# Scaling softmax rows on ScalarE, and a table of numbers for how early attention work goes on TensorE

## The chip, the cores and the metric

The kernel runs as one program on one core of a Trainium2 chip. The metric is the device time of one execution in microseconds, lower is better. The core has five engines with instruction streams of their own: TensorE (PE: matrix products), VectorE (DVE), ScalarE (ACT), GpSimd (POOL) and SyncE (SP, which only issues DMAs here). Each takes its instructions strictly in the order in which they were written, and they meet through semaphores.

## The reference

Two transformer blocks run one after the other on a sequence of 1024 tokens of width 1024, all in float32.

The first block has an RMS norm, a projection to 3080 columns, attention, an output projection and a gated feed-forward part. Its attention has two kinds of heads. Four differential heads compute two softmaxes each and subtract them; eight "fox" heads add a cumulative log-forget term to the scores:

```python
p = (jax.nn.softmax(jnp.where(chunk_mask, s1, NEG), axis=-1)
     - lam * jax.nn.softmax(jnp.where(chunk_mask, s2, NEG), axis=-1))
od = jnp.einsum('bhqk,bhkd->bhqd', p.astype(dv_t.dtype), dv_t)
sf = (jnp.einsum('bhqd,bhkd->bhqk', qfb, fk_t) * scale_f
      + cqb[:, :, :, None] - cum[:, :, None, :])
pf = jax.nn.softmax(jnp.where(causal, sf, NEG), axis=-1)
of = jnp.einsum('bhqk,bhkd->bhqd', pf.astype(fv_t.dtype), fv_t)
```

The second block has two gated convolutions, a stick-breaking attention (eight heads, sigmoids and a suffix product in place of a softmax) and a squared-ReLU feed-forward part. Its attention needs no row sum and no division.

## The kernel before, in words

Activations lie transposed, features on the 128 partitions and tokens along the free dimension. Each float32 product is made of three fp32r matmuls on a high part and a low part of both factors: `mm` steps, lines L1813, L1815 and L1818, 128x512 each. The high part of a weight piece is made by ScalarE (L2439), its low part by GpSimd (L2673). The feed-forward parts consist almost wholly of such steps.

Attention runs in twelve units: a0 to a3 (one differential head each, two softmaxes), b0 to b3 (two fox heads each), c0 to c3 (two stick-breaking heads each). While one unit's attention runs, the `mm` steps that project the next unit's queries, keys and values fill TensorE between its small matmuls; beside b3 and c3 the output projection fills it. A unit goes through groups of two query tiles of 128 rows, `c` = 0 to 3, that is up to 256(c+1) keys; with two query tiles in a group the number of a tile is `i`, 0 to 7, and its rows have 128(i+1) elements. A job is one tile of one softmax:

1. `scores` on TensorE (L1891, L1892) into one or two of four PSUM banks.
2. VectorE masks the diagonal and takes the row maximum: L2094 and L2096 for a differential head, L2104 and L2106 for a fox head (this one also adds the bias and writes the row to SBUF, in `Pb`).
3. `exp` on ScalarE (L2536), with the row sum in an accumulator. It goes to `Pb`, but for the second softmax of a differential pair, which goes to `P2`.
4. `norm` on VectorE: the reciprocal of the sum (L2113), then the scaling of the row in place (L2121). For the second of a pair it is instead one more tiny product (L2117) and the sum `P2 * factor + Pb` (L2119), which closes the pair.
5. `turn` on TensorE: transposes of `Pb` (L1905) through the identity into PSUM, which ScalarE copies to `PT` as the high part (L2553) and VectorE subtracts from as the low part (L2154; L2152 in the second block).
6. `pv` on TensorE: the products of `PT` with the values (L1923, L1926).

The order of the instructions on each engine comes from a planner that runs when the program is built. `work_order` lists all steps in one sequence; `engine_lanes` splits each step into parts, one for each engine, with what each needs, gives and takes (`about`, L83, prices an instruction in ns). `lay_out` (L2916) is a list scheduler: again and again it takes, over all engines, the part that can start first by its own account; of parts that can start at the same moment it takes the one with the lowest rank. For TensorE the rank is the place of the step in the sequence, less a head start: 20 places for `scores`, `turn` and `pv`, none for `mm` (`EARLIER`, L2896). So on TensorE a ready attention part goes ahead of ready `mm` parts up to 20 places before it. For the other engines the rank comes from how late a part may start in an earlier pass. A result is taken to reach other engines a fixed time after its part ends (`LATENCY`, L2897). The order that comes out is fixed in the program; on the chip, an engine whose next instruction isn't ready waits there, whatever else would be ready.

Of the kernel before, what the change touches and what calls it, by code (L numbers as in the profile page):

```python
# [11 lines left out]
ALU = mybir.AluOpType  # L12
# [18 lines left out]
DIFF, FOX, STICK = 0, 1, 2  # L31
# [51 lines left out]
def about(engine, op, a, k):  # L83
# [11 lines left out]
    if engine == "scalar":  # L95
        return 205 + 0.833 * n
    if engine == "gpsimd":
        if op == "dma_start":
            return 900.0
        return 150 + (1.2 if op == "tensor_scalar" else 2.4) * n  # L100
# [186 lines left out]
class Piece:  # L287
# [7 lines left out]
    def made(self):  # L295
        return ("w_sum", self.n) if self.kind == "sum" else (f"raw{self.v}", self.n)
# [523 lines left out]
class Attention:  # L820
    OB = 5

    def __init__(self, O, name, freed):
        self.O, self.name = O, name
        self.job = self.group = self.turned = self.bank = 0
        self.waiting = []
        self.p_given = [list(freed), list(freed)]
        self.pt_given = [list(freed), list(freed)]
        self.mix_given = list(freed)
        self.p2_given = list(freed)  # L830
        self.b_given = [list(freed), list(freed)]
        self.spills = {}
        self.held = self.direct = self.last_row = None

    def scores(self, u, a, i):
# [11 lines left out]
        self.job += 1  # L847
        return j

# [6 lines left out]
    def soft1(self, j):  # L856
# [3 lines left out]
        else:  # L860
# [3 lines left out]
                   slot=[("p", (self.name, j["no"] - 6))] if j["no"] >= 6 else [])  # L864
# [4 lines left out]
    def soft2(self, j):  # L869
# [5 lines left out]
        else:  # L875
            second = u.kind == DIFF and j["a"] == 1
            O.step("norm", j=j, second=second)
# [3 lines left out]
    def group_steps(self, g, u, a, c, jobs, slot, last):  # L881
# [13 lines left out]
        for kp in range(c + 1):  # L895
# [3 lines left out]
            O.step("turn", u=u, g=g, kp=kp, c=c, slot=slot, p=[("p", j["key"]) for j in jobs], tb=tb, given=given, x=x, pt=list(self.pt_given[x]))  # L899
# [1049 lines left out]
def vector_program(e, w, sg, T, steps):  # L1949
    PS = T.PS  # L1950
    stage, sm, rstd = T.stage, T.sm, T.rstd
    for s in steps:
# [155 lines left out]
        elif kind == "norm":  # L2108
# [6 lines left out]
            if s["second"]:  # L2115
                w.wait_ge(*sg.at("lam", 0))
                e.tensor_scalar(sm[:, o + 5:o + 6], sm[:, o + 4:o + 5], T.lamc, None, ALU.mult).then_inc(*sg.up("inverse", (j["key"], 1)))  # L2117
                w.wait_ge(*sg.at("inverse", (j["key"], 1)))
                e.scalar_tensor_tensor(dst, T.P2[:, 0:n], sm[:, o + 5:o + 6], dst, ALU.mult, ALU.add).then_inc(*sg.up("p", j["key"]))  # L2119
            else:  # L2120
                e.tensor_scalar(dst, dst, sm[:, o + 4:o + 5], None, ALU.mult).then_inc(*sg.up("p", j["key"]))  # L2121
# [307 lines left out]
def scalar_program(e, w, sg, T, steps):  # L2429
    PS, stage, sm = T.PS, T.stage, T.sm  # L2430
    for s in steps:
# [95 lines left out]
        elif kind == "exp":  # L2527
# [4 lines left out]
            for event in s["given"] + s["slot"]:  # L2532
# [4 lines left out]
                *sg.up("exp", j["key"]))  # L2537
        elif kind == "sticks":
# [357 lines left out]
EARLIER = {("tensor", "scores"): 20, ("tensor", "turn"): 20, ("tensor", "pv"): 20}  # L2896
LATENCY = dict(sync=1800.0, tensor=250.0, vector=100.0, scalar=100.0, gpsimd=100.0)  # L2897


def engine_lanes(T, sg, steps):  # L2900

    lanes = {}
    for engine, engine_program in ENGINES:
        lanes[engine] = {}
        for place, s in enumerate(steps):
            part = Part(place + s.get("later", 0) - EARLIER.get((engine, s["kind"]), 0), s)
# [217 lines left out]
```

## Time and profile before

| | us |
|---|---|
| median of 3 runs | 2392.83 (2390.09 to 2394.86) |
| profiled execution, its own time | 2385.94 |
| its span in the profile | 2384.1 |

| engine | busy us | share of the span |
|---|---|---|
| TensorE matmuls (PE) | 2339.3 | 98% |
| TensorE weight loads (PEld) | 1940.6 | 81% |
| VectorE (DVE) | 1889.7 | 79% |
| GpSimd (POOL) | 1085.8 | 46% |
| ScalarE (ACT) | 1068.1 | 45% |

The first block's attention lies at about 70 to 570 us of the span, the second block's at about 1400 to 1750 us. A matmul is drawn with its whole passage through the array (0.39 us for 512 columns), while the next one starts 0.23 us after it, so that a short wait can lie inside a busy stretch of PE. The weight load of a matmul shows the wait too, and shows more of it.

### The profile page before, as it was taken

How to read it: one execution, taken by the hardware profiler on the slowest of the kernel's cores; microseconds unless marked ns; L12 is line 12 of the kernel's file. 1: busy time of each engine (PE TensorE's matmuls, PEld its weight loads, DVE VectorE, ACT ScalarE, POOL GpSimd, SP SyncE). 2: the span in 40 equal slices, each digit the busy share in tenths (PEclk: the TensorE clock that was granted, in tenths of full speed). 3: DMA queues.
4: the chain of work that ended last, by engine and by line, in shares of the span. 5: the costliest groups of instructions: out<-in, count | busy, mean ns of one | idle time of the engine just before them, and what ended most of it. 6: DMA issues, size and time to landing. Idle time of an engine off the chain costs nothing.

```text
span 2384.1 us, 31607 instructions
## 1 busy us (share of the span) xinstructions
PE 2339.3 (98%) x11178; PEld 1940.6 (81%) x11178; DVE 1889.7 (79%) x2633; ACT 1068.1 (45%) x1842; POOL 1085.8 (46%) x762
## 2 busy tenths in 40 slices
PE   9999999999999999999999999999999999999998
PEld 7778888878788888888887878887878888888887
DVE  6778878783777998889967966778297898999986
ACT  6444556552533333353444436555163333544433
POOL 4745432311534664445543552431253465555553
PEclk9999999999999999999999999999999999999998
DMA  4312322242122323264513862223223444745522
GB/s 155 85 54 71 98 80 63 82 123 80 45 81 86 109 92 111 89 212 124 181 58 112 193 150 63 62 61 108 86 84 111 152 152 165 237 155 155 181 85 106
DMA packets 229979, 267.94 MB, mean 112 GB/s; under 512 B 18456, under 2 KB 139832, under 8 KB 229696
## 3 DMA queue, kind: packets, MB, share of 16 engines
q1 hardware_dynamic: 226224, 253.62, 34.0%
q0 software_dynamic: 3168, 11.54, 2.6%
q8 instruction: 90, 1.47, 0.3%
q10 hardware_dynamic: 432, 0.79, 0.1%
q14 instruction: 65, 0.53, 0.1%
HBM read 175.11 MB, written 60.34 MB: 99 GB/s over the span
## 4 chain that ended last, share of the span: by engine, by line
PE 89%; DVE 6%; ACT 1%; issue 1%; DMA 1%; POOL 1%; SPq 0%; POOLq 0%; DVEq 0%; ACTq 0%
PE PS L1813 25%; PE PS L1818 25%; PE PS L1815 25%; PE PS L1905 3%; PE PS L1923 2%; PE PS L1926 2%; PE PS L1891 2%; PE PS L1892 2%; DVE sm L2096 1%; DVE R L2270 1%; DVE Pb L2121 1%; DMA stage<-scr_mix 1%; DVE Pb L2119 0%; PE PS L1871 0%; DVE X L2318 0%
## 5 line engine op out<-in xcount | busy, mean ns | idle before, releaser
L1813 PE MATMUL PS<-R,wh 128*128 128x512 f32 x2872 | 1135.8, 395 | 5.4 <-DVE stage L2076 1.5
L1818 PE MATMUL PS<-R,wh 128*128 128x512 f32 x2872 | 1121.7, 391 | 3.6 <-DVE R L2266 2.0
L2673 POOL TENSOR_TENSOR lows<-values,wh 128x512 fp32r<-128x512 f32 (+1 forms) x486 | 694.4, 1434 | 905.4 <-ACT wh L2439 744.8
L1815 PE MATMUL PS<-R,lows 128*128 128x512 f32 x2564 | 1000.4, 390 | 0.1
L1818 PEld LDWEIGHTS PS<-R,wh 128*128 128x128 f32 x2872 | 539.6, 188 | 123.1 <-DVE R L2266 3.8
L1813 PEld LDWEIGHTS PS<-R,wh 128*128 128x128 f32 x2872 | 540.0, 188 | 115.6 <-DVE X L2318 3.2
L2439 ACT ACTIVATE wh<-values 128x512 fp32r<-128x512 f32 (+2 forms) x487 | 301.9, 620 | 644.4 <-PE PS L1818 638.7
L1815 PEld LDWEIGHTS PS<-R,lows 128*128 128x128 f32 x2564 | 482.3, 188 | 93.7 <-issue 3.1
L2318 DVE TENSOR_TENSOR X<-PS,X 128x1024 f32<-128x1024 f32 x154 | 187.2, 1216 | 23.7 <-PE PS L1818 22.9
L2673 POOL TENSOR_TENSOR late_r<-late,wh 128x512 fp32r<-128x512 f32 x77 | 108.2, 1406 | 121.1 <-DVE values L2215 54.5
L2553 ACT ACTIVATE PT<-PS 128x512 fp32r<-128x512 f32 (+1 forms) x200 | 108.6, 553 | 111.4 <-PE PS L1905 101.5
L1815 PE MATMUL PS<-R,late_r 128*128 128x512 f32 x308 | 119.8, 389 | 0.0
L1891 PE MATMUL PS<-R 128*128 128x512 f32 (+2 forms) x288 | 104.8, 367 | 12.5 <-ACT Pb L2536 3.8
L1905 PE MATMUL PS<-ident,Pb 128*128 128x128 f32 x720 | 106.2, 273 | 5.0 <-DVE Pb L2119 1.7
L2131 DVE TENSOR_TENSOR_SCAN Pb<-TABF,steps 128x128 f32<-128x128 f32 (+3 forms) x64 | 93.3, 1465 | 19.7 <-ACT TABF L2545 10.5
L2307 DVE TENSOR_TENSOR R1f<-R1f 128x512 f32<-128x512 f32 x88 | 95.5, 1115 | 12.8 <-ACT R1f L2628 11.9
L2221 DVE TENSOR_TENSOR stage<-PS,stage 128x512 f32<-128x512 f32 x140 | 94.3, 681 | 13.2 <-PE PS L1818 11.5
L1905 PEld LDWEIGHTS PS<-ident,Pb 128*128 128x128 f32 x720 | 85.4, 141 | 21.9 <-issue 4.8
L1892 PE MATMUL PS<-R 128*128 128x512 f32 (+2 forms) x288 | 97.2, 348 | 0.0
L1923 PE MATMUL PS<-PT,R 128*128 128x256 f32 x480 | 90.8, 285 | 4.6 <-DVE mix L2165 2.6
L1923 PEld LDWEIGHTS PS<-PT,R 128*128 128x128 f32 x480 | 79.2, 191 | 16.6 <-issue 6.4
L2439 ACT ACTIVATE wh<-late 128x512 fp32r<-128x512 f32 x77 | 48.5, 630 | 94.1 <-PE PS L1818 94.1
(269 smaller groups left out, 2920.6 us busy)
## 6 DMA issues: line engine op xcount, KB each, us to landing
scr_hid<-R1f SPq DMA_DIRECT2D x160, 256.0 KB, 2.7
values<-w_in_dram SPq DMA_DIRECT2D x88, 256.0 KB, 2.9
R1f<-scr_hid SPq DMA_DIRECT2D x88, 256.0 KB, 3.8
R0f<-scr_hid SPq DMA_DIRECT2D x86, 256.0 KB, 3.7
values<-w_ff_dram SPq DMA_DIRECT2D x60, 256.0 KB, 3.0
values<-w_ff_dram SPq DMA_DIRECT2D x100, 128.0 KB, 2.4
R<-R SPq DMA_DIRECT2D x96, 128.0 KB, 2.3
X<-X POOLq DMA_DIRECT2D x22, 512.0 KB, 5.8
```

The lines of the kernel that those rows point to most:

```text
L1813: e.matmul(PS[:, b, :], wh, high, start=s["start"], stop=False, skip_group_check=on)
L1815: e.matmul(PS[:, b, :], wl, high, start=False, stop=False, skip_group_check=on)
L1818: m = e.matmul(PS[:, b, :], wh, low, start=False, stop=s["stop"], skip_group_check=on)
L1891: e.matmul(S2[:, k0:k1], q, u.KH[:, a, k0:k1], start=True, stop=False)
L1892: m = e.matmul(S2[:, k0:k1], q, u.KL[:, a, k0:k1], start=False, stop=True)
L1905: m = e.transpose(PS[:, s["tb"], at:at + 128], T.Pb[:, s["slot"], par, 128 * kt:128 * kt + 128], T.ident[:, :])
L1923: e.matmul(o, lhs, T.PT[:, x, 0, kk], start=s["first"] and n == 0, stop=False)
L2307: e.tensor_tensor(T.hid_sum(a), one, other, op).then_inc(*sg.up("block", ("sum", *key)))
L2318: e.tensor_tensor(x, T.PS[:, s["b"]:s["b"] + 2, :], x, ALU.add).then_inc(*sg.up("block", s["key"]))
L2439: e.activation(T.wh[:, piece.h, 0:m], T.wv[piece.v][:, 0:m], ACT.Copy).then_inc(*sg.up("w_hi", piece.n))
L2553: e.activation(T.PT[:, s["x"], 0, 0:m], PS[:, s["tb"], 0:m], ACT.Copy, bias=bias).then_inc(*sg.up("pt_hi", key))
L2673: e.tensor_tensor(T.wl[piece.v][:, 0:m], T.wv[piece.v][:, 0:m], T.wh[:, piece.h, 0:m].bitcast(F), ALU.subtract).then_inc(*sg.up("w_lo", pi ...
```

## The change

Three things change.

**Scaling.** The row of a softmax that isn't the second of a pair is scaled by ScalarE (an ACTIVATE with function Copy and the reciprocal as its scale) instead of VectorE's L2121. The reciprocal stays on VectorE. These are 96 rows: 32 first rows of the differential pairs and 64 rows of the fox heads. `Attention.made` names the event that says that a row is ready, for the turns and for the reuse of the small columns six jobs later. VectorE's L2119 now waits for ScalarE's scaled first row.

**Head starts.** The single number 20 is replaced by a table, `AHEAD`: for each unit, three rows (`scores`, `turn`, `pv`) of four numbers, one for each group c.

**The planner's prices.** ScalarE's fixed part goes from 205 to 125 ns, and the time until its result is seen from 100 to 180 ns. GpSimd's price goes from 150 + 2.4n to 200 + 2.45n.

```diff
     if engine == "scalar":
-        return 205 + 0.833 * n
+        return 125 + 0.833 * n
...
-        return 150 + (1.2 if op == "tensor_scalar" else 2.4) * n
+        return 200 + (1.2 if op == "tensor_scalar" else 2.45) * n
...
+        self.past.append(self.made(j))
         return j
+
+    def made(self, j):
+        second = j["u"].kind == DIFF and j["a"] == 1
+        return ("exp", ("row", j["key"])) if j["u"].kind != STICK and not second else ("p", j["key"])
...
-                   slot=[("p", (self.name, j["no"] - 6))] if j["no"] >= 6 else [])
+                   slot=[self.past[j["no"] - 6]] if j["no"] >= 6 else [])
...
+            if second:
+                O.step("norm", j=j, second=True, first=(self.name, j["no"] - 1))
+            else:
+                O.step("norm", j=j, second=False)
...
@@ vector_program, kind "norm" @@
+                w.wait_ge(*sg.at("exp", ("row", s["first"])))
                 e.scalar_tensor_tensor(dst, T.P2[:, 0:n], sm[:, o + 5:o + 6], dst, ALU.mult, ALU.add).then_inc(*sg.up("p", j["key"]))
-            else:
-                e.tensor_scalar(dst, dst, sm[:, o + 4:o + 5], None, ALU.mult).then_inc(*sg.up("p", j["key"]))
...
@@ scalar_program @@
+        elif kind == "norm" and not s["second"]:
+            j = s["j"]
+            n, o = j["n"], j["o"]
+            dst = T.Pb[:, j["slot"], j["i"] % 2, 0:n]
+            w.wait_ge(*sg.at("inverse", j["key"]))
+            w.wait_ge(*sg.at("exp", j["key"]))
+            e.activation(dst, dst, ACT.Copy, scale=sm[:, o + 4:o + 5]).then_inc(*sg.up("exp", ("row", j["key"])))
...
-EARLIER = {("tensor", "scores"): 20, ("tensor", "turn"): 20, ("tensor", "pv"): 20}
-LATENCY = dict(sync=1800.0, tensor=250.0, vector=100.0, scalar=100.0, gpsimd=100.0)
+AHEAD = dict(
+    a0=((120, 20, 30, 14,), (80, 30, 25, 5,), (60, 25, 25, 5,)),
+    a1=((13, 45, 80, 15,), (25, 35, 15, 15,), (12, 36, 40, 10,)),
+    a2=((55, 58, 60, 100,), (20, 20, 20, 60,), (15, 30, 80, 10,)),
+    a3=((39, 0, 17, 40,), (31, 30, 8, 28,), (15, -15, 10, 15,)),
+    b0=((12, 5, 20, 15,), (25, 80, 20, 25,), (20, 10, -8, -4,)),
+    b1=((10, 42, -15, 15,), (80, 80, 27, 80,), (9, 65, 7, 10,)),
+    b2=((59, 10, -40, 18,), (-5, 0, 0, 0,), (5, 20, 5, 5,)),
+    b3=((-13, -20, 30, -13,), (60, 10, 9, 10,), (15, -20, 35, 25,)),
+    c0=((7, -10, 78, 10,), (68, 65, 170, 155,), (70, 11, 27, 20,)),
+    c1=((15, 0, -8, -6,), (40, -4, 20, 20,), (75, 115, -15, -15,)),
+    c2=((20, 15, 10, 20,), (12, 8, 84, 20,), (5, 5, 5, 5,)),
+    c3=((20, 20, 20, -20,), (-14, 28, 30, 28,), (12, 20, 20, 22,)),
+)
+LATENCY = dict(sync=1800.0, tensor=250.0, vector=100.0, scalar=180.0, gpsimd=100.0)
+
+
+def ahead_of(s):
+
+    if s["kind"] not in ("scores", "turn", "pv"):
+        return 0
+    u = s["u"] if "u" in s else s["j"]["u"]
+    by_group = AHEAD[u.name][("scores", "turn", "pv").index(s["kind"])]
+    return by_group[s["c"] if "c" in s else s["j"]["i"] // 2]
...
-            part = Part(place + s.get("later", 0) - EARLIER.get((engine, s["kind"]), 0), s)
+            part = Part(place + s.get("later", 0) - (ahead_of(s) if engine == "tensor" else 0), s)
```

## Rows read from the trace of the kernel before

**Rows 1.** The page's busy times, and its 40 slices of PE.

```profile
PE 2339.3 (98%) x11178; PEld 1940.6 (81%) x11178; DVE 1889.7 (79%) x2633; ACT 1068.1 (45%) x1842; POOL 1085.8 (46%) x762
PE   9999999999999999999999999999999999999998
```

**Rows 2.** Busy time by stretch: both attentions, then both feed-forward parts.

```profile
core 0: us, PE busy (x) PEld busy (x) DVE busy (x) ACT busy (x) POOL busy (x), PEclk, DMA share, GB/s
70.00:570.00 500.00, 479.95 (x2646) 403.73 (x2645) 392.77 (x910) 258.36 (x546) 191.41 (x148) 0.99 0.28 81
1400.00:1750.00 350.00, 340.24 (x1845) 287.87 (x1845) 230.65 (x295) 172.46 (x294) 122.37 (x78) 1.00 0.27 77
575.00:1400.00 825.00, 822.48 (x3606) 675.87 (x3606) 676.37 (x745) 327.28 (x497) 410.88 (x287) 1.00 0.39 116
1750.00:2340.00 590.00, 587.93 (x2584) 484.07 (x2583) 519.06 (x583) 252.16 (x425) 309.03 (x210) 1.00 0.46 149
```

**Rows 3.** Waits of PEld, 70 to 570 us: us, times, longest.

```profile
PEld PS L1891 <- ACT Pb L2536: 6.0, 6, 3.0
PEld PS L1891 <- DVE sm L2106: 4.2, 7, 1.4
PEld PS L1905 <- issue: 3.8, 8, 0.9
PEld PS L1923 <- issue: 3.8, 4, 1.9
PEld PS L1891 <- ACT P L2536: 3.3, 2, 2.1
PEld PS L1905 <- DVE Pb L2119: 2.5, 3, 0.9
...
PEld PS L1905 <- DVE Pb L2121: 2.3, 4, 0.9
```

**Rows 4.** The same for 1400 to 1750 us, the longest two.

```profile
PEld PS L1891 <- ACT TABF L2545: 3.2, 4, 1.6
PEld PS L1923 <- issue: 2.6, 4, 1.9
```

**Rows 5.** Timeline, two of the longest waits: start, us, engine, line.

```profile
119.87 0.45 PE L1891 MATMUL PS<-R 128*128 128x384 f32 x1 [1.55 <-ACT Pb L2536]
...
158.34 0.50 PE L1891 MATMUL PS<-R 128*128 128x512 f32 x1 [2.21 <-ACT Pb L2536]
```

**Rows 6.** Busy time by stretch, as Rows 2, around three falls of the clock.

```profile
121.50:126.50 5.00, 5.00 (x22) 3.98 (x20) 3.55 (x14) 2.10 (x6) 0.00 (x0) 0.66 0.00 0
159.00:164.00 5.00, 5.00 (x26) 4.68 (x25) 3.77 (x9) 0.80 (x3) 0.99 (x1) 0.66 0.13 28
514.00:519.00 5.00, 4.93 (x17) 3.83 (x16) 4.18 (x12) 1.30 (x3) 0.00 (x0) 0.66 0.23 58
```

**Rows 7.** Groups of VectorE, 70 to 570 us: xcount, busy us, mean ns, idle before.

```profile
L2121 DVE TENSOR_SCALAR Pb<-Pb,sm 128x128 f32<-128x128 f32 (+3 forms) x96 | 67.2, 700 | 3.4
```

**Rows 8.** Timeline: a scaling on VectorE beside a GpSimd instruction.

```profile
302.37 1.29 POOL L2673 TENSOR_TENSOR lows<-values,wh 128x512 fp32r<-128x512 f32 x1 [9.59 <-ACT wh L2439]
...
302.84 0.90 DVE L2121 TENSOR_SCALAR Pb<-Pb,sm 128x128 f32<-128x128 f32 x1
...
308.39 0.35 DVE L2121 TENSOR_SCALAR Pb<-Pb,sm 128x256 f32<-128x256 f32 x1
```

**Rows 9.** Groups of ScalarE, 70 to 570 us, as Rows 7.

```profile
L2553 ACT ACTIVATE PT<-PS 128x512 fp32r<-128x512 f32 (+1 forms) x120 | 64.9, 553 | 73.7 <-PE PS L1905 71.1 <-PE PS L1926 1.8
L2536 ACT ACTIVATE Pb<-Pb,sm 128x128 f32<-128x128 f32 (+3 forms) x64 | 49.4, 773 | 10.6 <-DVE sm L2106 10.2
```

**Rows 10.** The same, shapes kept apart.

```profile
L2553 ACT ACTIVATE PT<-PS 128x512 fp32r<-128x512 f32 x72 | 41.8, 596 | 34.6 <-PE PS L1905 34.2
...
L2536 ACT ACTIVATE Pb<-Pb,sm 128x512 f32<-128x512 f32 x8 | 5.7, 715 | 2.2 <-DVE sm L2106 2.1
L2573 ACT ACTIVATE R<-stage 128x512 fp32r<-128x512 f32 x8 | 4.8, 621 | 1.5 <-DMA stage<-scr_mix 1.5
```

**Rows 11.** Timeline: one exp on ScalarE, and the read of its accumulator.

```profile
312.07 0.72 ACT L2536 ACTIVATE Pb<-Pb,sm 128x512 f32<-128x512 f32 x1 [0.70 <-DVE sm L2106]
...
312.70 0.19 ACT L2536 ACTIVATION_READ_ACCUMULATOR Pb<-Pb,sm 128x1 f32 x1
```

More of the change, by code:

```diff
@@ L831, in __init__ @@
         self.b_given = [list(freed), list(freed)]
-        self.spills = {}
+        self.spills, self.past = {}, []
         self.held = self.direct = self.last_row = None
@@ L876, in soft2 @@
             second = u.kind == DIFF and j["a"] == 1
-            O.step("norm", j=j, second=second)
+            if second:
+                O.step("norm", j=j, second=True, first=(self.name, j["no"] - 1))
+            else:
+                O.step("norm", j=j, second=False)
             if second:
@@ L898, in group_steps @@
             self.turned += 1
-            O.step("turn", u=u, g=g, kp=kp, c=c, slot=slot, p=[("p", j["key"]) for j in jobs], tb=tb, given=given, x=x, pt=list(self.pt_given[x]))
+            O.step("turn", u=u, g=g, kp=kp, c=c, slot=slot, p=[self.made(j) for j in jobs], tb=tb, given=given, x=x, pt=list(self.pt_given[x]))
             if kp == c:
```

## The prediction

> **What bounds the kernel now.** I read the page's busy times first, then the stretches, then TensorE's waits. TensorE is busy for 2339.3 of 2384.1 us, and no slice but the last falls under nine tenths [rows 1]. So the change, which takes no matmul away and adds none, can only win back what TensorE waits: 44.8 us in all. The stretches say where [rows 2]. In the two feed-forward stretches, 1415 us long, TensorE idles 2.5 + 2.1 = 4.6 us. In the first attention it idles 500 - 479.95 = 20.1 us, in the second 350 - 340.24 = 9.8 us. The remaining 10 us lie at the start and the end of the program, which the change doesn't touch. So 30 us of visible idle time is what is at stake.
>
> Two things make the true loss larger. A matmul is drawn longer than the distance to the next one, 0.39 against 0.23 us, so each wait hides up to 0.16 us; the named waits of the weight loads of the first attention show how many there are, 34 in the seven rows of [rows 3] alone, so I add about 6 us there and 4 us in the second attention. And the clock falls: after the waits of 1.55 and 2.21 us at 120 and 158 us [rows 5], and once more at 514 us, a stretch of 5 us was granted 0.66 of the clock [rows 6]. With levels of 2.4 and 1.2 GHz, 0.66 means that 0.34 x 2 x 5 = 3.4 us ran at 1.2 GHz, which loses half of that, 1.7 us, three times: 5 us. The whole loss is thus 20 + 6 + 5 = 31 us in the first attention and 10 + 4 = 14 us in the second, 45 us together.
>
> What TensorE waits for in the first attention [rows 3]: its scores wait for a bank, which an exp on ScalarE (L2536) or VectorE's pass of a fox head (L2106) still reads, 6.0 + 4.2 + 3.3 = 13.5 us. Its transposes wait for a scaled row, L2119 or L2121, 2.5 + 2.3 = 4.8 us. And 7.6 us at transposes and value products have no named releaser ("issue"); I take them for waits of the same chain where several semaphores are involved. So some 26 us, by the weight loads' account, belong to the softmax chain. The planner never places a part before it is ready by its own account if another is ready, so these are places where the chip was later than the planner's prices said. That is also true of the head starts: a large one makes a part go at the very moment at which the planner thinks it ready, where every error of a price becomes a wait; a small one leaves slack.
>
> **The change part by part.** *VectorE loses the scalings*: 96 instructions, 67.2 us busy, mean 700 ns [rows 7]. It is busy 392.8 of 500 us there [rows 2], 79%; without them 325.6, 65%. That is more than their work: at 302.84 us a scaling of only 128 elements took 0.90 us and ended at 303.74, just after the GpSimd instruction beside it (302.37 + 1.29 = 303.66), while one of 256 elements alone took 0.35 us [rows 8]. So a part of the 700 ns is waiting for GpSimd, and that goes as well. The Trainium skill (SBUF — State Buffer, "Who interferes with whom") says the same of the two engines' shared port pair, and that ScalarE never waits on it; by that rule the moved scalings cost what they cost alone. This row agrees.
>
> *ScalarE gains them.* No Copy from SBUF to SBUF with such lengths is in the trace. The rows have 128 to 1024 elements, twelve of each length. Bounds: the exp on the same rows has a mean of 773 ns [rows 9], which would make 96 x 0.773 = 74 us; a 512-element copy out of PSUM takes 596 ns [rows 10], which would make 57 us. The nearest row is the 512-element copy from SBUF, 621 ns, against 715 for the exp of the same length [rows 10]; so I take 773 - 94 = 679 ns, 65 us. ScalarE goes from 258 to 323 of 500 us, 65%: both engines are then equally loaded. The Trainium skill speaks against the move (ScalarE: Activation LUTs, "Rules for kernel authors": use VectorE, not ScalarE, for a mul). By that rule each scaled row comes later than VectorE could give it; that would take the 4.8 us of waits for scaled rows up, and it speaks for the slower case below. Here VectorE's measured mean with its waits, 700 ns, and my 679 ns are equal, so the rule changes no term of my sum.
>
> *The chain of one row*: exp, reciprocal on VectorE, scaling, transposes. The scaling's own length is the same, and one more hand-over comes in, ScalarE to VectorE to ScalarE. Its price isn't in a row of its own; it is between nothing (the turn that follows has slack) and the gap between an exp's end and what it releases. What counts is the queue: the reciprocal and the row maxima no longer stand behind a scaling of 0.7 us on VectorE, which is the engine that was 79% full; the maxima are what the exps wait for, and those hold the banks. This gives back part of the 13.5 us at the scores. In return the copies to `PT` (L2553, 120 of them, 64.9 us) and the exps stand behind scalings on ScalarE, and a scaling that waits for a late reciprocal holds them up.
>
> *VectorE's L2119* now waits for ScalarE's first row: 32 pairs. Behind it stand the subtractions L2154 and the next maxima. The first row's scaling comes one job earlier in the sequence, so most of these waits are empty; I take 0 and keep up to 32 x 0.1 = 3 us.
>
> *The planner's prices.* An exp of 512 elements occupies ScalarE for 312.07 to 312.89 us, 0.82 us, with the accumulator's read [rows 11]. The planner said 0.63 and now says 0.55, with 0.10 and now 0.18 us until the result is seen. For exps the occupation gets worse by 0.08 us, for plain copies it comes closer to 0.62 or less. The sum of both figures is the same 0.73, so orders between engines hardly shift. Zero, with 2 us to either side. The GpSimd price for 512 elements goes from 1.38 to 1.45 us and matters only to weight pieces: zero.
>
> *The head starts.* These act on the first attention (31 us) and alone on the second (14 us), where nothing is scaled. They can't win more than the loss, and each number helps or hurts only its own group. In 48 groups the places are independent, and a wait that goes from one place can come back in the next. Bounds: 14 us won in the second attention, and as much lost again as it loses now in its scores and value products, 3.2 + 2.6 = 5.8 us [rows 4]. Nearest to what is named there, I take half of these, 3 us won.
>
> **The sum.** In the first attention I let half of the chain's 26 us go, by the freer VectorE and the numbers together, 13 us. Of the three clock falls one goes, 1.7 us. ScalarE's new waits cost 3 us and L2119's none. In the second attention 3 us go, half of them hidden before. That is 13 + 2 - 3 + 3 = 15 us by the weight loads' account, which overstates what TensorE loses (its named waits sum to more than the 20.1 us of idle time); with 0.8 for that, 12 us. Against the profiled execution's own 2385.9 us that makes 2373.9; it lies 6.9 us under the median of the runs shown, which is what I compare with: 2392.8 - 12 = 2381 us. What a measurement of this kernel can tell from no change is 0.2%, 4.8 us.
>
> **The rivals.**
>
> *The bubble moves to ScalarE, slower.* ScalarE works in order. Before each copy to `PT` it now idles 73.7 / 120 = 0.61 us on average [rows 9], waiting for the transposes; a scaling takes 0.68 us. Where a scaling falls into this gap it is just too long, and where it waits for a reciprocal it is much too long. The value products and the next transposes wait for the copy. If one in six of the 120 copies comes 0.68 us late and TensorE has no ready projection at that place in its fixed order, that is 20 x 0.68 = 14 us, less the 4.8 us of waits for VectorE's scaled rows that go: +9 us, 2402 us. From one copy in twelve on (7 us) it eats the gain of VectorE's relief. For it: the gap is shorter than the scaling, and the exps' price got worse. Against it: ScalarE still idles 177 us of 500, and the planner knows of the scalings. Chance 0.14.
>
> *Nothing to be told.* The numbers and the move exchange waits. TensorE's waits come from errors of the prices, and these are no smaller than before: 2392.8 +- 4.8, say 2391. Chance 0.19. To this belongs that the head starts don't act: they decide only between parts that are ready at the same moment, and where no projection is left to choose from (late in b3 and c3) they decide nothing.
>
> *The whole chain's waits go.* The softmax chain's 26 us shrink to a quarter, all three clock falls go (5 us), and the second attention loses half of its 14 us: 0.8 x 20 + 5 + 7 = 28 us, 2365 us. For it: the numbers differ by group, so they can answer the places one by one. Chance 0.17.
>
> *As forecast*, 7 to 20 us faster: 0.50.
>
> **How the numbers follow.** Faster by over 0.2%: 0.50 + 0.17 and a little of the rest of neither side, 0.68. Within 0.2%: 0.18. Slower: 0.14. The range takes in the unknown terms of the sum (3 us for L2119, 2 for the prices, 6 for the second attention) and reaches to the fuller win above and to just beyond no change below: 2367 to 2396 us, which leaves out about a tenth at either end.
>
> **What would show it right or wrong.** In the profile after: VectorE's L2121 gone and its busy time in the first attention near 326 us; 96 new ACTIVATEs on ScalarE of some 680 ns, and ScalarE near 323 us there. TensorE's waits at the scores for exps and for L2106 down by half from 13.5 us, those for scaled rows (now by ScalarE, and L2119) not above 4.8 us; one or two falls of the clock instead of three. Idle time of TensorE near 12 us in the first attention and near 7 us in the second, nothing changed in the feed-forward parts. I am wrong if the waits for the copies to `PT` and their subtractions (L2154) grow by more than what goes at the scores, or if the feed-forward parts change, where I see nothing for the change to act on but the prices.

## The result, and the profile after

The changed kernel takes 2363.84 us (median of 4 runs, 2361.98 to 2365.70) against 2391.46 for the one before (4 runs, 2389.61 to 2394.86): ratio 0.9883, 95% interval 0.9866 to 0.9900, some 28 us faster. The forecast was 12 us (2381, range 2367 to 2396): the direction was right, the size too small by more than half, and the time lies below the range.

The page's busy times and PE slices of the changed kernel, to be set beside [rows 1]:

```profile
PE 2332.3 (99%) x11178; PEld 1938.4 (82%) x11178; DVE 1840.2 (78%) x2537; ACT 1130.2 (48%) x1937; POOL 1082.4 (46%) x762
PE   9999999999999999999999999999999999999998
```

The number of matmuls is the same; ScalarE is busy 62 us longer and VectorE 50 us less. To see where the time went, a mark is needed that lies at the same point of the work in every kernel. The sum of squares of each norm that follows an attention or a feed-forward part is such a mark: a matmul `PS<-mix,ones`. Its starts (first and last of four) in the changed kernel, at the seam after the first attention, after the first feed-forward part, and after the second attention:

```profile
L1868 PE MATMUL PS<-mix,ones x4: 592/592/697, 625.4 to 626.8; 128*128 128x512 f32 x4
...
L1868 PE MATMUL PS<-mix,ones x4: 590/592/595, 1257.8 to 1259.9; 128*128 128x512 f32 x4
...
L1868 PE MATMUL PS<-mix,ones x4: 592/592/697, 1738.7 to 1740.1; 128*128 128x512 f32 x4
```

The same in the first profile of the kernel before:

```profile
L1860 PE MATMUL PS<-mix,ones x4: 592/592/697, 645.4 to 646.8; 128*128 128x512 f32 x4
...
L1860 PE MATMUL PS<-mix,ones x4: 590/592/595, 1276.7 to 1278.8; 128*128 128x512 f32 x4
...
L1860 PE MATMUL PS<-mix,ones x4: 592/592/697, 1762.1 to 1763.5; 128*128 128x512 f32 x4
```

From mark to mark, the first stretch (with the first attention) went from 645.4 to 625.4 us, the feed-forward part from 631.3 to 632.4, the stretch of the second attention from 485.4 to 480.9, the rest from 622.0 to 624.2: 21.2 us, the difference of the two spans. Nearly all of the gain in this pair of profiles is in the first attention. That is partly luck of the pair: the changed kernel's profile has 6.8 us at the lower clock level, 1.2 GHz, in the second attention, and the first profile before has none there. A second profile of the kernel before (below) has the same 6.8 us; against it the four stretches change by -19.7, +1.1, -9.3 and +2.3 us; the spans differ by 25.6 us.

```profile
1422.00:1432.00 10.00, 10.00 (x50) 9.06 (x50) 5.87 (x12) 3.55 (x7) 0.00 (x0) 0.66 0.00 0
```

Two figures account for the two attention stretches: the sum of the weight loads' waits in them, over all rows of the view that [rows 3] are from, and half of the time at 1.2 GHz. In the first stretch the waits went from 46.6 to 31.1 us, in the second attention's from 24.0 to 16.3. A stretch less both figures is nearly the same in all twenty profiles of this document: 592 to 595 us for the first, 460 to 462 for the second attention's, while the stretches themselves run from 624 to 662 and from 478 to 490. So a microsecond less of weight loads' waits is about a microsecond less of time.

Busy time by stretch (columns as in [rows 2]; the attentions now end earlier):

```profile
70.00:550.00 480.00, 471.99 (x2642) 399.03 (x2641) 329.68 (x813) 321.05 (x641) 190.55 (x148) 1.00 0.30 84
1380.00:1730.00 350.00, 345.37 (x1863) 293.49 (x1862) 229.78 (x299) 174.32 (x296) 126.76 (x80) 0.99 0.27 77
```

TensorE idles 8.0 us in the first (20.1 before) and 4.6 us in the second (9.8). PEclk reads 1.00 in the first: none of the three falls of [rows 6] is left; the 0.99 in the second are the 6.8 us above. Waits of the weight loads there, 70 to 555 us, against [rows 3]:

```profile
PEld PS L1899 <- ACT P L2543: 4.1, 8, 0.8
PEld PS L1913 <- issue: 3.7, 9, 0.9
PEld PS L1931 <- issue: 3.5, 5, 1.9
PEld PS L1913 <- ACT Pb L2551: 2.2, 5, 1.2
...
PEld PS L1913 <- DVE Pb L2128: 0.7, 1, 0.7
```

L1899 are the scores: 4.1 us with 0.2 more in a smaller row, where it was 13.5, and no wait above 0.8 us where there were 3.0 and 2.1. L1913 are the transposes: for scaled rows they wait 2.9 us (2.2 for ScalarE's, L2551, 0.7 for L2128), where it was 4.8. The rows without a releaser hardly moved, 7.2 against 7.6. The second attention's longest two, against [rows 4]:

```profile
PEld PS L1931 <- issue: 1.7, 1, 1.7
...
PEld PS L1899 <- ACT TABF L2559: 1.0, 1, 1.0
```

ScalarE's two groups, 70 to 555 us, against [rows 9]:

```profile
L2551 ACT ACTIVATE Pb<-Pb,sm 128x128 f32<-128x128 f32 (+3 forms) x96 | 72.6, 769 | 2.5 <-DVE sm L2121 2.3
L2567 ACT ACTIVATE PT<-PS 128x512 fp32r<-128x512 f32 (+1 forms) x119 | 64.7, 553 | 50.1 <-PE PS L1913 40.8 <-PE PS L1934 8.3
```

VectorE's relief shows at the exps of the differential heads. What ScalarE idled for before the exps (waited for: us, times), in the kernel before and then in the changed one:

```profile
  DVE sm L2096: 46.2, 34
```

```profile
  DVE sm L2104: 21.6, 17
  DVE Pb L2128: 8.8, 6
```

L2096 and L2104 are the row maximum of these heads. The wait for it is halved, and is so with the scaling alone (23.5 us). The second row is a new wait: exps of second rows stand until L2128 (L2119 before) has read `P2`.

### The profile page after: what moved, and what is told of

Same layout as the page of the kernel before. It is cut to its first block, busy times and chain, and to the rows that moved or that the text cites. A ratio compares the mean times of both kernels' runs of the same rounds, so it can differ in the third digit from the quotient of the medians.

```text
span 2362.9 us, 31816 instructions
## 1 busy us (share of the span) xinstructions
PE 2332.3 (99%) x11178; PEld 1938.4 (82%) x11178; DVE 1840.2 (78%) x2537; ACT 1130.2 (48%) x1937; POOL 1082.4 (46%) x762
## 4 chain that ended last, share of the span: by engine, by line
PE 91%; DVE 3%; POOL 2%; issue 1%; ACT 1%; DMA 1%; SPq 0%; POOLq 0%; DVEq 0%; ACTq 0%
PE PS L1821 26%; PE PS L1826 26%; PE PS L1823 26%; PE PS L1913 3%; PE PS L1899 2%; PE PS L1931 2%; PE PS L1934 2%; PE PS L1900 2%; POOL mix L2752 1%; PE PS L1879 1%; PE PS L1887 0%; PE PS L1848 0%; PE PS L1868 0%; DVE R L2196 0%; PE PS L1942 0%
## 5 line engine op out<-in xcount | busy, mean ns | idle before, releaser
L2687 POOL TENSOR_TENSOR lows<-values,wh 128x512 fp32r<-128x512 f32 (+1 forms) x486 | 687.2, 1420 | 914.8 <-ACT wh L2446 755.1
L1913 PE MATMUL PS<-ident,Pb 128*128 128x128 f32 x720 | 108.5, 274 | 2.8 <-ACT Pb L2551 1.7
L2161 DVE TENSOR_TENSOR PT<-PS,PT 128x512 fp32r<-128x512 f32 (+1 forms) x120 | 75.2, 635 | 41.0 <-ACT PT L2567 39.9
L1899 PE MATMUL PS<-R 128*128 128x512 f32 (+2 forms) x288 | 103.3, 363 | 2.6 <-ACT P L2543 1.7
L1913 PEld LDWEIGHTS PS<-ident,Pb 128*128 128x128 f32 x720 | 86.2, 141 | 20.1 <-issue 4.2
```

The source lines that it names most:

```text
L1899: e.matmul(S2[:, k0:k1], q, u.KH[:, a, k0:k1], start=True, stop=False)
L1913: m = e.transpose(PS[:, s["tb"], at:at + 128], T.Pb[:, s["slot"], par, 128 * kt:128 * kt + 128], T.ident[:, :])
L2687: e.tensor_tensor(T.wl[piece.v][:, 0:m], T.wv[piece.v][:, 0:m], T.wh[:, piece.h, 0:m].bitcast(F), ALU.subtract).then_inc(*sg.up("w_lo", pi ...
```

## The experiments

All times below are medians; "against before" is the ratio of the runs to the runs of the kernel before on the same chip, with its interval. 0.001 is 2.4 us. The stretches are those from mark to mark of each profile: first attention, first feed-forward part, second attention, rest.

| kernel | us | against before | stretches of its profile, us |
|---|---|---|---|
| before, first profile | | 1 | 645.4, 631.3, 485.4, 622.0 |
| before once more | 2390.2 | 0.9996 (0.9986 to 1.0006) | 645.1, 631.3, 490.2, 621.9 |
| scaling only | 2378.5 | 0.9953 (0.9941 to 0.9966) | 633.5, 631.4, 490.0, 621.8 |
| table only | 2384.8 | 0.9982 (0.9973 to 0.9991) | 641.7, 632.7, 489.9, 621.8 |
| prices only | 2391.5 | 1.0011 (1.0002 to 1.0020) | 649.2, 632.3, 484.2, 624.0 |
| scaling + prices | 2380.1 | 0.9962 (0.9950 to 0.9975) | 631.8, 633.0, 488.0, 624.1 |
| table + prices | 2378.4 | 0.9948 (0.9936 to 0.9961) | 643.0, 632.5, 477.9, 624.1 |
| scaling + table | 2371.4 | 0.9919 (0.9905 to 0.9932) | 627.7, 631.6, 489.3, 621.2 |
| all three (the change) | 2363.8 | 0.9883 (0.9866 to 0.9900) | 625.4, 632.4, 480.9, 624.2 |
| its table in c only | 2373.3 | 0.9929 (0.9916 to 0.9941) | 632.4, 633.2, 477.6, 624.1 |
| its table in a, b only | 2371.5 | 0.9923 (0.9911 to 0.9936) | 623.6, 632.2, 489.4, 624.1 |
| head start 10 everywhere | 2380.1 | 0.9956 (0.9943 to 0.9968) | 635.1, 632.5, 483.9, 625.8 |
| table rotated | 2380.9 | 0.9962 (0.9948 to 0.9975) | 639.4, 632.5, 483.3, 624.1 |
| table + 3 | 2373.4 | 0.9932 (0.9918 to 0.9945) | 630.2, 632.6, 486.2, 624.2 |
| ScalarE's old price | 2376.0 | 0.9944 (0.9931 to 0.9956) | 630.8, 632.5, 487.5, 621.9 |
| GpSimd's old price | 2365.6 | 0.9901 (0.9888 to 0.9915) | 625.3, 633.3, 480.7, 623.9 |
| idle load on VectorE | 2368.6 | 0.9911 (0.9898 to 0.9925) | 628.6, 631.9, 482.0, 624.3 |
| second copy on ScalarE | 2400.3 | 1.0043 (1.0031 to 1.0056) | 662.1, 632.2, 479.6, 624.3 |
| product on VectorE in the chain | 2380.1 | 0.9958 (0.9946 to 0.9971) | 641.3, 632.3, 480.3, 624.1 |
| ScalarE's old price after the last seam | 2359.7 | 0.9878 (0.9863 to 0.9893) | 624.7, 632.4, 480.1, 621.4 |

**Each part alone, and in pairs.** Undone in the changed kernel: the table by returning one number from `ahead_of`, the scaling by putting back the two lines of the diff that took it off VectorE (and taking out what was added for it), the prices by their old figures. By the diff, undoing all three gives the kernel before; this was not run.

```diff
+    return 20
...
+                e.tensor_scalar(dst, dst, sm[:, o + 4:o + 5], None, ALU.mult).then_inc(*sg.up("p", j["key"]))
...
-        return 125 + 0.833 * n
+        return 205 + 0.833 * n
```

Scaling only: 

> The changed kernel with only the scaling on ScalarE: head starts of 20 everywhere and the planner's old prices. Theory A (the relief of VectorE carries the gain; the table only trims): 14 us or more faster than before, that is 2377 us or less, and VectorE's L2121 class of waits gone from the TensorE rows. Theory B (the table and the order that comes out of it carry the gain): within 7 us of before, 2385 to 2398 us. Theory C (nothing carries it alone; the table is fitted to exactly these prices and this placement of the scaling): 2385 to 2405 us, possibly slower, with new waits at the transposes for rows on ScalarE.

Table only: 

> The kernel before with only the table of head starts; the scaling stays on VectorE and the prices stay old. Theory A: 0 to 8 us faster, 2383 to 2391 us. Theory B: 14 us or more faster, 2377 us or less. Theory C: no gain or slower, 2388 to 2410 us, because the numbers were fitted to another order.

Prices only: 

> The kernel before with only the planner's three prices changed. The prediction set them at zero with 2 us to either side: 2389 to 2394 us (theories A and B). Theory C allows 5 us and more either way, since every change of a price gives another order on all engines.

Scaling and prices: 

> The changed kernel with head starts of 20 everywhere: scaling on ScalarE and new prices, no table. Theory A: within 8 us of the changed kernel, 2364 to 2372 us. Theory B: 2382 to 2392 us, all of the gain gone with the table. Theory C: anywhere from 2375 to 2400 us, but at least 10 us slower than the changed kernel.

Table and prices: 

> The changed kernel with the scaling put back on VectorE: table and new prices. So far, against before: scaling alone -11 us, table alone -4 us, prices alone +3 us, scaling with prices -9 us, all three -28 us. Theory 1 (the table fits the one order that these prices and this placement give; most of its worth is lost if either goes): -2 to -8 us, 2381 to 2387 us. Theory 2 (the table needs the prices, not the scaling, and its worth of 19 us then adds to the scaling's): -16 us or more, 2373 us or less.

Scaling and table: 

> The changed kernel with the planner's old prices: scaling on ScalarE and the table. Theory 1: the fit is broken; no better than scaling alone with the table's own 4 us, 2374 to 2382 us. Theory 2: the table without the prices is worth about 4 us here too, 2374 us. Theory 3 (table and scaling go together and the prices are idle, as the prediction had it): 2362 to 2367 us.

No theory of the first four held whole. The scaling alone brings 0.47%, 11 us, with the first stretch 12 us shorter and the others as before: near theory A, but short of its 14. ("As before" is said of the second profile of the kernel before, with 490.2 us for the second attention; the 12 us are 9 us of weight loads' waits and 3.4 us of falls, two of three being gone.) The table alone brings 4 us (0.18%), the prices alone cost 3. Yet on top of scaling and prices the table brings 0.9962 - 0.9883 = 0.79%, 19 us. The pairs say with what it interacts. With the new prices and no scaling it still brings 1.0011 - 0.9948 = 0.63%, 15 us; with the scaling and the old prices only 0.34%, 8 us. So the scaling adds much the same everywhere (0.47, 0.49, 0.63, 0.65%), while the prices are a loss of 0.1% without the table and a gain with it (0.36% with the scaling, 0.34% without). The expected figures of theory 2 for table and prices (2373 or less) and of theory 1 (2381 or more) both missed the 2378 that was measured; for scaling and table, theory 2's figure (2374 or less) and theory 1's (2374 to 2382) lie on either side of 2374, and 2371 speaks for theory 2; theory 3, idle prices, fell at 2371.

**Where the table acts.** The kernel with the table in c only; the other has `'c'` in place of `'ab'`.

```diff
+    if u.name[0] in 'ab':
+        return 20
```

Table in c only: 

> The changed kernel with head starts of 20 in the first block's attention (units a and b) and the table's in the second's (c). It splits the table's 19 us on top of scaling and prices. If the worth lies in the first attention, where the loss was 31 of 45 us: 2374 to 2379 us, the first attention as long as without the table, the second as in the changed kernel. The prediction gave the second attention 3 us of gain; then this kernel is 3 us under 2380.

Table in a and b only: 

> The changed kernel with the table's numbers in the first attention and 20 in the second. By the prediction's 3 us for the second attention: 2366 to 2369 us. If half of the table's worth lies in the second: 2371 to 2375 us. Theory 1 adds that the two halves need not sum to 19 us, if an order in the first attention shifts what reaches the second.

Against scaling + prices (0.9962), c's numbers bring 0.33%, 8 us, a's and b's 0.39%, 9 us; together 17 of 19. The stretches agree: the second attention takes 477.6, 477.9 and 480.9 us with c's numbers and new prices, 484.2, 488.0 and 489.4 with 20 and new prices, and 489.3 and 489.9 with the numbers and old prices. The falls of the clock blur this, since each profile has none to three of them there. The weight loads' waits in the stretch don't: 16.1, 16.5 and 16.3 us in the first group, 21.9, 24.8 and 26.1 in the second, 24.0 and 23.4 in the third. So c's numbers gain only together with the new prices. The prediction had 3 us for all of this.

**What the table's worth hangs on.**

```diff
+    return 10
...
-    by_group = AHEAD[u.name][...]
+    by_group = AHEAD[u.name[0] + str((int(u.name[1]) + 1) % 4)][...]
...
-    return by_group[s["c"] if "c" in s else s["j"]["i"] // 2]
+    return 3 + by_group[s["c"] if "c" in s else s["j"]["i"] // 2]
```

Ten everywhere: 

> The changed kernel with a head start of 10 everywhere (20 gave 2380 us). It tells the table's worth from the plain effect of a smaller number. If the table's 17 to 19 us come from its mean or its sign: well under 2380 us, towards 2370. If they come from single places: 2376 to 2386 us, a difference like that between any two orders.

Rotated: 

> The changed kernel with the table's rows moved on by one unit inside each kind (a0 uses a1's numbers, a3 uses a0's, and so for b and c). The numbers, their mean and their spread are the same. If the table's worth is in the single places: all of the 19 us are lost or more, 2378 to 2390 us. If it lies in the general shape (larger early, smaller late; more for turns): at least half stays, under 2372 us.

Plus three: 

> The changed kernel with 3 added to each of the table's 144 numbers: the same differences between groups, every attention part 3 places earlier. If the table's worth is a fit of single decisions of the planner (its PE order changes in many places even so): a good part of the 19 us lost, 2368 to 2380 us. If the pattern between groups is what counts: 2361 to 2367 us.

ScalarE's old price: 

> The changed kernel with the planner's old prices for ScalarE (205 ns fixed, 100 ns until seen); GpSimd's stays new. The old prices together cost 8 us on top of table and scaling (2371). If the table's fit to the prices is what counts, ScalarE's, which touches every part of the chain, breaks more of it: 2368 to 2374 us, most of it in the second attention, which was 8 us longer with the old prices. If it is GpSimd's: within 3 us of the changed kernel, 2361 to 2367 us.

GpSimd's old price: 

> The changed kernel with the planner's old price for GpSimd (150 + 2.4n); ScalarE's stays new. If ScalarE's price carries the fit: 2361 to 2367 us. If GpSimd's does, through the weight pieces: 2368 to 2374 us.

Twenty everywhere, ten everywhere and the rotated table are the same within 1.5 us (0.9962, 0.9956, 0.9962): in the whole kernel the numbers' mean, spread and general shape are worth nothing. By stretch this is a sum of two things. In the first, the rotated table's weight loads wait 42.7 us, against 35.6 with twenty everywhere and 31.1 with the table in its place; in the second attention they wait 18.3 us, against 24.8 and 16.3, so that there most of the gain survived the rotation, by luck or by a shape that the units share. Three places more on every number lose 0.49%, 12 of 19 us. That fits a list of single decisions better than a pattern; which decisions matter was not tried. The table's worth also hangs on ScalarE's price: with the old one 0.61%, 15 us, are gone, more than expected and more than with both old prices together (0.9919), in both attentions, while GpSimd's old price costs 0.18%, 4 us, and the two intervals overlap.

**What the scaling's move gives, and how near the slower rival was.** Three kernels keep every engine's order (their traces show the changed kernel's sequence on every engine, with the 96 added instructions) and add work that the planner doesn't see: an idle row maximum on VectorE behind the reciprocal, a plain copy of the row in ScalarE's queue before the scaling, and a product by 1.0 of the row on VectorE for which the scaling waits.

```diff
+                last = loads.get("last")
+                if last is not None:
+                    w.wait_ge(*sg.at("load", last))
...
+                e.reduce_max(sm[:, 116:117], T.rstd[:, 0:3 * n // 4], AX).then_inc(*sg.up("load", j["key"]))
...
+                e.activation(dst, dst, ACT.Copy).then_inc(*sg.up("plain", j["key"]))
+                w.wait_ge(*sg.at("plain", j["key"]))
...
+                w.wait_ge(*sg.at("inverse", j["key"]))
+                e.tensor_scalar(dst, dst, 1.0, None, ALU.mult).then_inc(*sg.up("plain", j["key"]))
```

Idle load on VectorE: 

> The changed kernel, every engine's order of instructions kept, with an idle row maximum of 3n/4 elements (its result is used by nothing) added on VectorE behind each of the 96 reciprocals, where the scaling stood: some 96 x 0.61 = 58 us of VectorE's time given back, none on the path of the row itself and none that competes with GpSimd. Theory R (relief: the 11 to 15 us that the scaling's move brings come from VectorE's shorter queue): 8 to 15 us slower than the changed kernel, 2372 to 2379 us, all of it in the first attention. Theory O (it is the other order, or the missing competition with GpSimd, and not VectorE's load): less than 4 us slower, under 2368 us.

Second copy on ScalarE: 

> The changed kernel, orders kept, with each of the 96 scalings on ScalarE preceded by one more plain Copy of the same row in place: ScalarE busy for some 65 us more in the first attention, and each row 0.68 us later. It measures how near the slower rival of the prediction was (ScalarE's queue holds up the copies that TensorE waits for). If ScalarE has room: under 4 us slower, below 2368 us. If its queue is as tight as VectorE's: 8 to 20 us slower, 2372 to 2384 us.

Product on VectorE in the chain: 

> The changed kernel, orders kept, with a product by 1.0 of the row in place on VectorE between each of the 96 reciprocals and ScalarE's scaling, which waits for it. Each row is some 0.6 to 0.7 us later, as in the kernel with two copies on ScalarE (37 us slower than the changed kernel), but the added work stands in VectorE's queue. If those 37 us came from the row's own lateness: 2390 to 2402 us here too. If they came from ScalarE's queue (the copies to PT and the exps behind the scalings): no more than 12 us slower than the changed kernel, 2366 to 2376 us.

The added groups in the three profiles, 70 to 550 us for the first, 70 to 590 for the others:

```profile
L2128 DVE TENSOR_REDUCE sm<-rstd 128x1 f32<-128x96 f32 (+3 forms) x96 | 56.1, 585 | 0.0
```

```profile
L2552 ACT ACTIVATE Pb<-Pb 128x128 f32<-128x128 f32 (+3 forms) x96 | 64.9, 676 | 2.2 <-DVE sm L2121 2.1
```

```profile
L2124 DVE TENSOR_SCALAR Pb<-Pb 128x128 f32<-128x128 f32 (+3 forms) x96 | 58.0, 604 | 3.3
```

Some 60 us each time, and three prices, in us over the changed kernel by its ratio: 0.28%, 7 us; 1.60%, 38 us; 0.75%, 18 us. The first is load alone. By the ratio it lies between the two theories, with an interval (0.9898 to 0.9925) that just touches the changed kernel's (0.9866 to 0.9900); by the profiles it is 3 us in the first stretch. The third is about the same load, plus 0.6 us on each row's path, so the path is worth some 11 us at most: the product competes with GpSimd, as the scaling did (of 1024 elements it took 0.70 us in the seven of twelve cases with no GpSimd instruction beside it, and up to 1.79 us in the others), and no run takes the two apart. The second is at least as late for the row, 20 us dearer than the third, and above both ranges expected for it. So neither expected outcome of the last kernel was met: the later row and the place in ScalarE's queue both count, the queue more. The weight loads' waits in the kernel with two copies, 70 to 590 us:

```profile
PEld PS L1913 <- ACT Pb L2554: 14.6, 10, 2.6
PEld PS L1913 <- issue: 8.0, 10, 2.4
PEld PS L1899 <- ACT P L2543: 4.7, 10, 0.8
PEld PS L1931 <- issue: 4.1, 9, 0.7
PEld PS L1934 <- DVE PT L2161: 3.8, 10, 0.8
PEld PS L1913 <- ACT PT L2570: 3.4, 4, 1.2
PEld PS L1931 <- ACT stage L2575: 2.7, 3, 1.4
```

and with the product on VectorE:

```profile
PEld PS L1913 <- ACT Pb L2556: 7.5, 10, 1.8
PEld PS L1913 <- issue: 6.9, 12, 1.1
```

The transposes wait for the scaled row, twice as long in the first; and in the first there are waits for other work of ScalarE's queue, the copies to `PT` (L2570) and to `stage` (L2575). The scores, which decided before, wait little more than in the changed kernel (4.7 + 2.1 us for exps with two copies, 4.6 + 1.1 with the product, 4.1 + 0.2 without either). The first stretch of the kernel with two copies has four falls of the clock besides, 6.8 of its 37 us more than the changed kernel; the one with the product has none.

**The profile that the sum was made on.**

Before once more: 

> The kernel before once more, for a second profile: the first one's own time, 2385.9 us, was 5 us under the median of its runs, and it showed no fall of the clock in the second attention, where most other kernels' profiles have one or two of 3.4 us at 1.2 GHz. If falls that come and go from run to run make this difference, this profile shows 2388 to 2393 us with one to three falls more, each worth 1.7 us; if not, the same three falls and the time lost elsewhere.

The second profile's span is 4.4 us longer, all of it in the second attention, 490.2 against 485.4 us. Busy time by stretch, around three of its falls of the clock:

```profile
383.00:389.00 6.00, 5.32 (x23) 4.71 (x24) 5.58 (x15) 3.76 (x10) 0.00 (x0) 0.72 0.23 91
1445.00:1451.00 6.00, 6.00 (x28) 5.03 (x26) 2.90 (x4) 2.63 (x5) 0.00 (x0) 0.72 0.00 0
1636.00:1642.00 6.00, 5.95 (x24) 4.83 (x24) 4.45 (x6) 2.15 (x5) 0.00 (x0) 0.72 0.41 131
```

The two late ones are new and worth 1.7 us each, 3.4 of 4.8 us; the one at 384 us stands in place of that at 514. Both of these follow a wait that is in both profiles. In the first and then in the second:

```profile
383.45 0.47 PE L1891 MATMUL PS<-R 128*128 128x512 f32 x1 [1.23 <-DVE sm L2106]
...
513.18 0.47 PE L1923 MATMUL PS<-PT,R 128*128 128x256 f32 x2 [1.62 <-issue]
```

```profile
383.61 0.47 PE L1891 MATMUL PS<-R 128*128 128x512 f32 x1 [1.24 <-DVE sm L2106]
...
513.88 0.47 PE L1923 MATMUL PS<-PT,R 128*128 128x256 f32 x2 [1.60 <-issue]
```

So two more falls, within the one to three expected, and one exchanged. The first profile was a lucky one in the second attention, where the sum looked for 14 us.

**A version that is no slower than either.**

```diff
-        return 125 + 0.833 * n
+        return (205 if TAIL[0] else 125) + 0.833 * n
...
+            TAIL[0] = part.tail = place >= first_of_tail
...
-        part.end = end + LATENCY["sync" if part.bytes else engine]
+        part.end = end + (100.0 if part.tail and engine == "scalar" else LATENCY["sync" if part.bytes else engine])
```

> The changed kernel with ScalarE's old price (205 and 100 ns) only for the steps from the second seam on, where the last feed-forward part starts; all before it keeps the changed kernel's prices. All profiles with ScalarE's new price need 624 us from that seam to the end, those with the old one 622. If the price does this: 2 us faster than the changed kernel, 2360 to 2363 us, the last stretch 622 us and the others unchanged. If the order that comes in from the attention does it: no difference.

2359.7 us, 0.9878 against before. The last stretch is 621.4 us where the changed kernel has 624.2, and the others are within 1.2 us of it: ScalarE's new price costs 2 to 3 us in the last feed-forward part, though TensorE's order differs from the changed kernel's at only 6 of 11178 places. By the ratio it is 1 us faster than the changed kernel, which its interval can't tell from none.

## Why the prediction was right and wrong

*What bounds the kernel*: right. TensorE does the same work in less idle time, and the feed-forward parts gave nothing; they lose 1 and 2 us, the 2 by ScalarE's new price.

*The pool*: too small. In the first attention 31 us were counted, 5 of them falls; the stretch holds 46.6 us of weight loads' waits and 5 of falls. In the second it was 14 us against 24.0, and 27 with the second profile's falls. 28 us went; the sum let 12 go.

*VectorE loses the scalings, ScalarE gains them*: right in sign, place and load. VectorE has 329.7 us (326 foreseen), ScalarE 321.1 (323). A scaling took 769 ns, not 679: at my upper bound, the exp's price. The move brings 11 us alone, in the first attention.

*The chain of one row*: right that the exps and so the scores come earlier (13.5 to 4.3 us), and right in size: I let half of the chain's 26 us go, and the same rows now sum to 14.4 us, of which the head starts have a share that no run splits off. ScalarE's new waits, for which I took 3 us off, didn't come: the waits for scaled rows fell from 4.8 to 2.9 us. And all three falls of the clock went, 5 us, where I had one.

*L2119's wait*: at ScalarE's rows it sums to 1.5 us of idle VectorE, within the bound of 3. I didn't see what stands behind it: the exps of second rows now wait 8.8 us for `P2`, and the scores wait 4.1 us for exps into `P2`. Whether the one makes the other wasn't tried.

*The planner's prices*, "zero, with 2 us to either side": a failed step. Alone they cost 3 us (interval 0.5 to 5), which is near the bound; with the table they gain 8. I judged that a sum of two figures that stays 0.73 us hardly shifts orders. It does: between scaling only and scaling with prices, the traces show a different matmul at 1893 of TensorE's 11178 places. That ScalarE is free 80 ns earlier in the planner's account is my explanation of it.

*The head starts*, 3 us in the second attention and a share of 13 in the first: the failed step, and the larger. Measured 8 and 9 us, 17 to 19 together. My reason to halve was that 48 places exchange waits among themselves. The rotated table and the plain tens show that, over the whole kernel, other numbers do just this. These numbers don't, with the new prices, which is nearest to what my third rival said, with 17% and 2365 us. Its time is right, but by other terms: the chain's waits fell to over half, not to a quarter, and the new falls in the second attention weren't in it. That it comes within 2 us of the measured time is luck.

*The factor 0.8* for the weight loads' account had no support and was wrong: by the twenty profiles a microsecond of these waits is about one of time. By the marks the first stretch is 20 us shorter: 15.5 us of weight loads' waits and 5 of falls. TensorE's visible idle time fell by only 11.4 us there; by difference, the other 4 lay hidden in drawn matmuls. The sum in its own terms, against what was measured: waits in the first attention 13 - 3 = 10, measured 15.5; falls 2, measured 5; second attention 3, measured 8; all times 0.8, measured 1; feed-forward parts 0, measured a loss of 3.

*ScalarE as the new place of waiting*: the rival didn't come, but it was near. Its arithmetic (a scaling of 0.68 us in a gap of 0.61) was met with 0.77 us and a mean gap of 50.1 / 119 = 0.42 us, and still the waits at L1913 for scaled rows fell. The planner places these scalings, which I take for the reason: a second such load that it doesn't see costs 38 us. The rule of the Trainium skill (ScalarE: Activation LUTs, "Rules for kernel authors": use VectorE, not ScalarE, for a mul) holds here for the row alone, and more clearly than the two means say (769 against 700 ns). Of the 96 scalings on VectorE, 59 had no GpSimd instruction beside them and took the same time for each length to within 10 ns, 0.29 us for 128 elements to 0.75 for 1024. The other 37 took up to 1.78 us. Were all as short as the shortest of their length, the mean would be 519 ns: 17 us of the 67 were waiting beside GpSimd. So the row costs ScalarE about half as much again as VectorE alone, and the kernel still gains 11 us by the move.

```profile
L2121 DVE TENSOR_SCALAR Pb<-Pb,sm x96: 285/617/1781, 80.7 to 560.1; 128x128 f32<-128x128 f32 x12, 128x256 f32<-128x256 f32 x12, 128x384 f32<-128x384 f32 x12, 128x512 f32<-128x512 f32 x12
```

(The three times are the shortest, the median and the longest, in ns.)

Open: of the move's 11 to 15 us, an idle load gives back 7 by the ratio and 3 by the profiles. How the rest divides between GpSimd's interference, which went too, and the other order (a different matmul at 1112 of TensorE's places between the kernel before and scaling only) wasn't tried by itself.

## What to carry to other kernels

When one engine is 98% busy and its order is fixed ahead, its visible idle time understates what its waits cost. Here the weight loads' waits and half of the time at the lower clock gave the length of a stretch within 2 us, and the change won a third of the waits in the two attention stretches (70.6 to 47.4 us). A table of head starts can bring more than the change that looks like the main one (17 to 19 us against 11 to 15), but its worth holds for the prices and the places for which it was made: change either and measure again. When work moves to a less busy engine, ask what that engine delivers to the bottleneck: here 60 us of unplanned work cost 3 to 7 us beside the path on VectorE, 18 in the path there, and 38 on ScalarE.

## What the runs showed of the hardware

A scaling operand costs ScalarE 0.10 us: in one profile the same rows of 512 elements took

```profile
L2554 ACT ACTIVATE Pb<-Pb,sm 128x512 f32<-128x512 f32 x12 | 8.7, 723 | 0.4
...
L2552 ACT ACTIVATE Pb<-Pb 128x512 f32<-128x512 f32 x12 | 7.5, 622 | 0.5 <-DVE sm L2121 0.5
```

with a per-partition scale and without one. My nearest row, a copy of 621 ns, had no scale; that is the 90 ns by which I was short. On VectorE the same operand costs 0.06 us: without GpSimd beside it, a scaling of 1024 elements by a column took 753 ns and a product by the constant 1.0 took 695; for 128 elements it was 286 and 227.

Two executions of the same program, with the same order on every engine, differ by 4.4 us in their profiles. Both have falls of the clock at about 121 and 159 us; one has a third at 514, the other at 384, 1446 and 1637 us. The waits of 1.2 and 1.6 us at 383 and 513 us are in both, and each was followed by a fall in one of the two only.
